# Spreading a norm's factors by DMA through a DRAM row, and running an FFN's normalisation and convolution one panel further behind

### Which function is being tuned?

```python
def conv_ffn(h, w_up, conv_w, conv_b, w_down):
    z = causal_dwconv(h @ w_up, conv_w) + conv_b      # 3 taps along the tokens
    g, v = jnp.split(z, 2, axis=-1)
    return (jax.nn.silu(g) * v) @ w_down

def reference(x, ...):                                 # DEPTH 1, D_MODEL 1024, FFN_WIDTH 2816
    x = x + mixer_gmlp(rms_norm(x, a_norm_g[0]), ...)
    x = x + conv_ffn(rms_norm(x, ffn_norm_g[0]), ffn_w_up[0], ffn_conv_w[0], ffn_conv_b[0], ffn_w_down[0])
    return rms_norm(x, final_norm_g)
```

### What does the change do?

The factors of the second norm are written by ScalarE's DMA queue to a row of 258 numbers in DRAM, and read back by a DMA that repeats the row in all 128 partitions. GpSimd multiplies the two halo columns by `has_past`. The diagonal, its product with ones and the two copies out of PSUM for this norm are gone, and `Z_LAG` is 3 in place of 2.

```diff
--- before.py
+++ after.py
@@ -64,8 +64,10 @@
     EARLY = 12
     LAST_PANELS = 2
     HALF_COLS = COLS // 2
-    Z_LAG = 2
+    Z_LAG = 3
     WARM_UPS, WARM_COLS = 17, HALF_COLS
+
+    r2_row = nc.dram_tensor("r2_row", (WIDE,), f32, kind="Internal").ap()
 
     ctx = ExitStack()
     with ctx:
@@ -212,6 +214,9 @@
         diag_ready = sem("diag_ready")
         norm_spread = sem("norm_spread")
         r_wide_ready = sem("r_wide_ready")
+        r2_row_made = sem("r2_row_made")
+        r_x2_spread = sem("r_x2_spread")
+        past_masked = sem("past_masked")
         normed_ready = sem("normed_ready")
         h_hi_ready = sem("h_hi_ready")
         h_ready = sem("h_ready")
@@ -271,7 +276,6 @@
             return ws_own[:, c - 1, :, s, :] if c else ws_halo[:, :, s, :]
 
         X2_WINDOWS = (0, P, WIDE - P)
-        X2_PARTS = ((0, P, 0), (0, P, P), (OWN, P, 2 * P))
 
         @block.sync
         def _(sp):
@@ -388,6 +392,16 @@
                 if SPLIT <= p + SPLIT < KT:
                     x_hi(p + SPLIT)
                     square_x(p + SPLIT)
+
+                if p == Z0 + 1:
+                    act.wait_ge(root_ready, 3)
+                    act.dma_start(r2_row[0:TOKENS].rearrange("(c n) -> n c", n=P), r_x2[:, 0:CH - 1],
+                                  allow_slow_non_contiguous=True).then_inc(r2_row_made, 16)
+                    act.dma_start(r2_row[TOKENS:WIDE].unsqueeze(1), r_x2[OWN:P, CH - 1:CH],
+                                  allow_slow_non_contiguous=True).then_inc(r2_row_made, 16)
+                if p == Z0 + 2:
+                    act.wait_ge(r2_row_made, 2 * 16)
+                    act.dma_start(r_wide[:, 1, :], r2_row.partition_broadcast(P)).then_inc(r_x2_spread, 16)
 
                 for n in DRAIN_BEFORE.get(p, ()):
                     v_drain(*divmod(n, CH))
@@ -628,15 +642,8 @@
                 if p == Z0:
                     dve.wait_ge(sums_done, 2)
                     mean_of(mean_x2[:, :], ps[:, SUM_BANKS[1], 0:CH], D)
-                    dve.wait_ge(root_ready, 3)
-                    spread(r_x2, X2_PARTS)
-                if p == Z0 + 1:
-                    dve.wait_ge(norm_spread, 2)
-                    nc.vector.tensor_scalar(r_wide[:, 1, 0:HALO], ps[:, NORM_BANKS[1], 0:HALO], has_past, None,
-                                            ALU.mult).then_inc(r_wide_ready, 1)
-                    nc.vector.tensor_copy(r_wide[:, 1, HALO:WIDE],
-                                          ps[:, NORM_BANKS[1], HALO:WIDE]).then_inc(r_wide_ready, 1)
-                    dve.wait_ge(r_wide_ready, 3)
+                if p == Z0 + Z_LAG:
+                    dve.wait_ge(past_masked, 1)
 
                 j = p - Z0 - Z_LAG
                 if 0 <= j < EARLY:
@@ -798,7 +805,10 @@
                     pool.wait_ge(x2_summed, m - 1)
                 nc.gpsimd.tensor_tensor(x2_sq[:, 0, :], x2_sq[:, 0, :], x2_sq[:, m, :], ALU.add).then_inc(x2_summed, 1)
             root(r_x2[:, :], mean_x2[:, :], 3)
-            pool.wait_ge(r_wide_ready, 3)
+            pool.wait_ge(r_x2_spread, 16)
+            nc.gpsimd.tensor_scalar(r_wide[:, 1, 0:HALO], r_wide[:, 1, 0:HALO], has_past, None,
+                                    ALU.mult).then_inc(past_masked, 1)
+            pool.wait_ge(past_masked, 1)
             normed_tiles(1)
             for c in range(2):
                 root(r_out[:, c:c + 1], mean_out[:, c:c + 1], 4 + c)
@@ -999,9 +1009,6 @@
                     pe.wait_ge(x2_summed, KT - 1)
                     pe.wait_ge(x2_done, KT)
                     sum_squares(SUM_BANKS[1], x2_sq[:, 0, :], X2_WINDOWS)
-                if j == 1:
-                    pe.wait_ge(diag_ready, 2 * CH)
-                    spread_norm(NORM_BANKS[1])
 
             def down(half, c, q, t):
                 return product(ps[:, D_BANKS[half][c], :], parts(prod, 2 * q + t, slice(c * P, (c + 1) * P)),
@@ -1011,7 +1018,7 @@
             for half in range(2):
                 for c in range(2):
                     if half == 0:
-                        pe.wait_ge(r_wide_ready, 3)
+                        pe.wait_ge(mean_ready, 3)
                     else:
                         pe.wait_ge(tapped, 2 * UP)
                     for m in range(COLS // P):
```

### Where does the old version spend its time?

How to read it: one execution, slowest core, us unless ns; L and a number is a source line. 1 busy time by engine, 2 the same in 40 slices (tenths; PEclk the granted TensorE clock), 3 DMA queues, 4 the chain that set the end, 5 groups by cost and what they waited for, 6 DMA issues and landing times.

```text
span 373.1 us, 6370 instructions; the slowest of 8 cores (371.2 to 373.1 us)
## 1 busy us (share of the span) xinstructions
PE 364.9 (98%) x2501; PEld 339.1 (91%) x2501; DVE 267.5 (72%) x413; ACT 215.3 (58%) x350; POOL 42.5 (11%) x68
## 2 busy tenths in 40 slices
PE   7999999999999999999999999999999999999994
PEld 6888888898999999999999999999999998888882
DVE  2685569688677787656799999988888887445322
ACT  3772795788445535554485678665666555334413
POOL 1001104310222440011422000000000000000001
PEclk9999999999999999999999999999999999999998
DMA  7999433456556527556564466776565655665303
GB/s 176 321 286 289 155 112 112 119 164 173 183 191 189 171 59 194 177 200 212 166 181 143 150 202 195 209 200 198 175 177 184 205 168 173 184 211 169 113 2 112
DMA packets 19614, 65.29 MB, mean 175 GB/s; under 512 B 2304, under 2 KB 3712, under 8 KB 19456
## 3 DMA queue, kind: packets, MB, share of 16 engines
q1 hardware_dynamic: 19152, 64.34, 56.2%
q10 hardware_dynamic: 432, 0.53, 0.4%
HBM read 63.82 MB, written 1.05 MB: 174 GB/s over the span
## 4 chain that ended last, share of the span: by engine, by line
PE 95%; DMA 2%; issue 1%; ACT 0%; SPq 0%; DVE 0%; POOLq 0%; POOL 0%; DVEq 0%
PE ps L811 89%; PE ps L915 3%; DMA w_raw<-weights 2%; PE ps L859 1%; PE ps L860 1%; PE ps L1018 0%; PE ps L835 0%; PE ps L874 0%; PE ps L872 0%; PE ps L841 0%; ACT w_hi L369 0%; POOLq L71 0%; POOL r_out L760 0%; DVE scratch L752 0%; PE ps L882 0%
## 5 line engine op out<-in xcount | busy, mean ns | idle before, releaser
L479 DVE TENSOR_TENSOR w_lo<-w_raw,w_hi 128x1024 fp32r<-128x1024 f32 x111 | 137.9, 1245 | 67.1 <-ACT w_hi L322 66.8
L322 ACT ACTIVATE w_hi<-w_raw 128x1024 fp32r<-128x1024 f32 x111 | 116.7, 1054 | 92.7 <-PE ps L811 86.6
L811 PE MATMUL ps<-operand_a,w_hi 128*128 128x258 f32 x768 | 138.4, 282 | 0.0
L811 PEld LDWEIGHTS ps<-operand_a,w_hi 128*128 128x128 f32 x768 | 119.0, 189 | 0.0
L811 PE MATMUL ps<-operand_a,w_lo 128*128 128x258 f32 x384 | 108.8, 283 | 0.0
L811 PE MATMUL ps<-operand_b,w_hi 128*128 128x258 f32 x448 | 82.4, 285 | 0.0
L811 PEld LDWEIGHTS ps<-operand_a,w_lo 128*128 128x128 f32 x384 | 72.5, 189 | 0.0
L811 PEld LDWEIGHTS ps<-operand_b,w_hi 128*128 128x128 f32 x448 | 69.4, 189 | 0.3
L811 PE MATMUL ps<-operand_b,w_lo 128*128 128x258 f32 x224 | 63.3, 283 | 0.0
L811 PE MATMUL ps<-w_hi,operand_c 128*128 128x512 f32 x176 | 55.7, 395 | 0.0
L811 PE MATMUL ps<-w_hi,operand_a 128*128 128x512 f32 x156 | 49.4, 395 | 0.0
(11 more groups left out here) (103 smaller groups left out, 314.8 us busy)
## 6 DMA issues: line engine op xcount, KB each, us to landing
w_raw<-weights SPq DMA_DIRECT2D x111, 512.0 KB, 4.1
w_raw<-weights SPq DMA_DIRECT2D x6, 256.0 KB, 7.0
x<-x_t SPq DMA_DIRECT2D x8, 192.0 KB, 8.4
row<-v_bias SPq DMA_DIRECT2D x1, 1024.0 KB, 9.5
b_s<-gate_bias SPq DMA_DIRECT2D x1, 516.0 KB, 10.9
row<-out_gain SPq DMA_DIRECT2D x1, 512.0 KB, 6.8
out<-scratch ACTq DMA_DIRECT2D x2, 256.0 KB, 2.6
ws<-gate_w SPq DMA_DIRECT2D x1, 256.0 KB, 9.9
```

Source lines behind the costliest of these rows:

```text
L322: nc.scalar.activation(w_hi[:, p % SPLIT, :], w_raw[:, p % RAW, :], ACT.Copy).then_inc(w_hi_ready, 1)
L479: nc.vector.tensor_tensor(w_lo[:, p % SPLIT, :], w_raw[:, p % RAW, :], w_hi[:, p % SPLIT, :].bitcast(f32), ALU.subtract).then_inc(w_ready, 1)
L811: mm = nc.tensor.matmul(out_ap, left[l], right[r], start=first and n == 0, stop=last and n == 2)
```

### How fast was the old version?

| what | value |
|---|---|
| time, median of 3 runs (range) | 375.76 us (375.56 to 375.82) |
| the profiled execution: its time, and the span of its slowest core | 374.85 us, 373.1 us |
| spans of the eight cores | 371.2 to 373.1 us |
| PE, DVE, ACT, POOL busy, of the span | 98%, 72%, 58%, 11% |
| DVE busy in 183 to 190, 190 to 197, 197 to 204, 218 to 225 us | 6.32, 6.79, 6.83, 6.71 of 7.00 us |
| DVE busy in 260 to 300 us | 34.44 of 40.00 us |
| the root that gives r of the second norm (POOL, L760) | 180.83 us, for 0.86 us |
| chain that ended last | PE 95%, DMA 2%, issue 1% |

### Did it help?

The edit cost 5.8% of the run time.

The changed kernel takes 397.0 and 397.6 us where the kernel before takes 374.8 to 375.8: the ratio is 1.058 (95% interval 1.055 to 1.061), some 22 us more.

The account below looks back on a forecast made before the run. TensorE was taken to bound the kernel; its 0.43 us saving was swallowed, while 0.8 us from the extra lag and 0.6 us from VectorE's later start added 1.4 us: 377.1 us, 8 times in 10 between 375.4 and 379.2.

Parts of the forecast that it names:

- two DMAs priced at 2.9 us each: Row write, then broadcast, from 181.7 us: each was to land 2.9 us after issue, like a small DMA in the trace.
- The direction: Whole kernel: slower by over 0.2% given 0.67, within 0.2% 0.26, faster by over 0.2% 0.07.
- 0.6 us late: VectorE's split of 190.46 us was to move to about 191.1 us, behind the write, broadcast and GpSimd's work.
- the steps behind the broadcast: GpSimd's mask and first normed tile after the broadcast, bringing the first h_lo to about 190.2 us.
- slow four-byte packets: In the DMAs of the factors: if slow, they would be the upper end of the range, 379.2 us.
- the forecast's 1.4: Total added time: 0.8 us at panel 18 from the lag plus 0.6 us from VectorE's later start.
- VectorE's extra stage: Before panel 12's taps: another split, taps, h_lo and normalisation, 3.2 us, so taps end near 230.5 us.
- 2.4 us behind them: Free time between the end of panel 12's taps at 227.33 us and panel 18's start at 229.70 us.
- without idle time: VectorE was said to run without idle time from 190 to 227 us, making its deadline tight.
- the 0.43 us of the dropped product: TensorE's path before the next w_lo product: 0.67 us less 0.24 us goes, swallowed by the wait at panel 18.
- The other side: VectorE sheds diagonal and copies, DMAs land early, no panel waits: 375.3 us; faster by over 0.2% given 0.07.

### Why the prediction failed: two DMAs priced at 2.9 us each, which took 18 and 8

**The direction, and the place.** The forecast was slower, 377.1 us and most likely not over 379.2: VectorE, kept busy by the extra stage of lag, would free the PSUM banks of the FFN-up panels too late, and TensorE would wait at panel 18, for panel 12's convolution taps. The time is 397.0 and 397.6 us. TensorE does wait for VectorE, at panel 18 too (1.16 us), but the long wait, 16.72 us, is at panel 6, the first that uses a bank again and so waits until panel 0 has been normalised; the prediction named no wait there.

**The main cause.** The row of 258 factors is written to DRAM as 258 pieces of four bytes, side by side. The DMA that reads it back could only be issued 17.7 us after the second write. With the row written as one piece at the same place it could be issued after 3.5 us, and the kernel took 1.0158 of the time before in place of 1.058: 15 to 16 of the 22 us. With the same 258 four-byte writes 64 or 512 bytes apart ScalarE waited 2.3 to 3.6 us for them instead of 16. So the cost needs the writes to be neighbours; their number, their size, the round trip through DRAM or the weights' traffic alone don't make it. What goes on at the DRAM, and whether neighbouring writes would be as slow without the weights' traffic, no run shows.

**The step that failed.** The prediction priced both DMAs, the write of the row and the broadcast, at 2.9 us each, the landing time of a load of 128 pieces of 64 bytes *into SBUF*, and so let VectorE start its busy stretch 0.6 us late. It started 21.0 us late (its split of panel 7 at 211.47 for 190.46 us). That is made of: the write, 18.1 us from the first issue (15.2 too few); the broadcast, 7.8 us (4.9 too few); GpSimd's root, which took 1.83 us and not 0.86 (1.0 too few); the steps behind the broadcast were 0.9 us shorter than assumed. The sum of what was missed, 15.2 + 4.9 + 1.0 - 0.9 = 20.2 us, is the gap between 377 and 397. With the row in one piece the same sum is 0.6 for the write (3.5 us), 4.7 for the broadcast (7.6 us), 1.0 - 0.9, and the forecast's 1.4: 6.8 us, where 6.2 to 6.7 were measured. On core 5 the shares differ, 11.1 us from the second write and 14.8 for the broadcast, and the sum doesn't. The prediction did name slow four-byte packets, as the upper end of its range, and gave them 2 us; no row of the trace of before showed such a write, so no bound could be drawn from it, and the range should have been left open there.

**VectorE's extra stage was right.** It was to cost 3.2 us between VectorE's split of panel 7 and the end of panel 12's taps: this stretch is 39.95 us in the changed kernel (211.47 to 251.42) and was 36.87 (190.46 to 227.33), 3.1 us more. Panel 18, which waits for these taps, was to start 2.4 us behind them in the kernel before; with the lag alone, the product kept, TensorE had one wait of 0.7 us for the taps, which is 3.1 less 2.4, and the kernel took 1.0032 (1.0014 to 1.0049) of the time before. VectorE wasn't quite without idle time, as the prediction has it: it was busy for 35.87 of the 36.87 us. The prediction's own sum with the measured start, 21.0 + 3.1 - 2.4 = 21.7 us, gives the shift of panel 18 (229.70, as worked out for the kernel before, to 251.47 us: 21.8) and the whole 22.

**What TensorE saves.** The prediction let the 0.43 us of the dropped product be swallowed. That fits, since TensorE waits for VectorE behind it; no run measured it by itself.

**The other side did not come.** The prediction's way to 375.3 us was that both DMAs land early, VectorE starts ahead and no panel waits. No run had that. The nearest is core 2 of the kernel with the row in one piece and the load from 128 different places: at most 2.6 us for the write and 4.0 for the load. There VectorE started 1.6 us late and the span was 374.1 us, with 371.2 to 373.1 in the kernel before. The kernel as a whole, which goes by its slowest core, took 396.5 us beside 392.2.

**Where ScalarE's wait stands was no cause.** ScalarE waits for the row's write in front of its split of panel 6 and so made that split only at 201.39 us. But VectorE had made the panel's low part from it by 203.7 us, and TensorE was waiting for the factors until 211.4.

**The clock.** TensorE was idle from 194.7 to 211.4 us, and its granted clock fell from 1.00 (2.4 GHz) to 0.50 (1.2 GHz) in the slice from 198 us; it was 0.50 still in 211 to 214 us and 0.78 as a mean of 214 to 217:

```profile
211.00:214.00 3.00, 2.60 (x12) 2.60 (x13) 2.85 (x6) 2.33 (x4) 0.74 (x1) 0.50 0.00 0
214.00:217.00 3.00, 3.00 (x22) 3.00 (x22) 2.96 (x5) 2.37 (x4) 0.74 (x1) 0.78 0.51 180
217.00:220.00 3.00, 3.00 (x28) 3.00 (x27) 2.89 (x6) 2.94 (x6) 0.75 (x1) 1.00 0.48 175
```

Three us hold 12 and 22 products there in place of 25. This didn't lengthen the kernel: VectorE was busy for 38.91 of the 39.95 us from 211.47 to 251.42, with gaps of 0.1 us as before, and TensorE's 40.06 us from panel 6 to panel 18 are that stretch. What the lower clock took from TensorE it had in hand: on the way to panel 18 it waited for a normalisation three more times (1.2 us together), and 1.16 us for the taps.

### What carries over to other kernels?

A column of factors should not be turned into a row by four-byte writes to neighbouring DRAM addresses, which cost 15 to 16 us here: count the pieces and where they fall, not the bytes. If a small DMA has to be costed and the trace has none of its kind, the time of another kind is no bound; the range must say so. And before a stage of lag is added, add up the busiest engine's stretch until the first buffer comes free: here spare time of 2.4 us met 3.1 us of work, which the trace of before told to within 0.1 us.

### What was not expected of the hardware?

- 258 four-byte writes to one kilobyte of DRAM slowed the core's other DMA traffic, not only their own queue: a load of weights landed after 17.6 to 19.3 us in place of 4 on seven cores, and on four of the eight cores nothing moved from 188 to 194 us. The Trainium skill, page "DMA: Bandwidth & Descriptors", section "Specifications", says that below 512 bytes a DMA engine reads, modifies and writes. The size alone didn't make the cost here: the same four-byte writes at 64 bytes' distance, eight of them in every 512 bytes, were waited for 2.3 to 3.2 us. That the updates of one place follow one another would fit; no run here shows the inside of it.
- The Trainium skill, page "DMA: Bandwidth & Descriptors", section "Back-pressure in remote DMA", says for writes between cores that stalled writes hold up the other queues of their DMA engine too. Here the writes were to DRAM, and the queue of the weights was held up as well. Whether it is by the same way isn't shown: on core 5 the traffic stayed at 12 to 31 GB/s from 194 to 202 us, after its own writes had passed at 193.45.
- The landing of one and the same broadcast, 128 times a row of 1032 bytes, went from 2.9 to 7.8 us over cores and runs in which its writes were quick. 128 reads of as many different rows took 3.9 to 6.0 us, so that reading one place costs more isn't shown.
- GpSimd's root of 128 x 3 numbers took 1.83 us in the changed kernel, where VectorE's split of 1.23 us ran beside it (from 180.82 us), and 0.86 us on all cores of the kernel before and of the one with the lag alone, where VectorE waited for the root to build its diagonal. So without the diagonal the root is 1.0 us slower; that VectorE's work beside it is the reason fits, but was not tested by itself.
